# Split products in another order, and constants' products in front of waits

**Profiler page.** One profiled execution on the slowest core, in us unless ns is written; L12 is line 12 of the kernel. 1 busy time (PEld: TensorE's weight loads), 2 busy tenths in 40 slices (PEclk: granted clock), 3 DMA queues, 4 the chain that ended last, 5 costly groups with the idle time before them and its releaser, 6 DMA issues.

```text
span 2462.7 us, 29173 instructions
## 1 busy us (share of the span) xinstructions
PE 2257.6 (92%) x11366; PEld 1050.5 (43%) x11366; DVE 1265.1 (51%) x2492; ACT 1225.5 (50%) x2127; POOL 225.7 (9%) x296
## 2 busy tenths in 40 slices
PE   6989999999899999899999999979996999879994
PEld 2333653444343444344444446533332444533332
DVE  5456646545545546676654594643115644553113
ACT  6543555666556675666664763631115664431112
POOL 0000000000000420000000000011231000011231
PEclk9999999999999999999999999989997999889997
DMA  5220001222222210222213231429984230328995
GB/s 192 86 96 9 1 35 69 103 103 82 94 99 96 103 69 35 86 103 103 82 71 120 88 97 50 199 109 371 401 315 153 74 139 37 155 102 322 397 419 228
DMA packets 68393, 338.17 MB, mean 137 GB/s; under 512 B 12214, under 2 KB 12524, under 8 KB 53900
## 3 DMA queue, kind: packets, MB, share of 16 engines
q1 hardware_dynamic: 50800, 266.10, 28.5%
q0 software_dynamic: 17456, 70.21, 7.5%
HBM read 372.92 MB, written 23.10 MB: 161 GB/s over the span
## 4 chain that ended last, share of the span: by engine, by line
PE 78%; DVE 10%; ACT 7%; issue 3%; DMA 2%; POOL 0%; DVEq 0%; SPq 0%; POOLq 0%; ACTq 0%
PE PB L377 11%; PE PB L379 11%; PE PB L378 11%; PE PB L3168 9%; PE PB L3192 5%; PE PB L1645 3%; PE PB L1647 3%; PE PB L1646 3%; DVE WS L315 2%; PE PB L396 2%; PE PB L398 2%; PE PB L397 2%; ACT junk L256 2%; PE PB L3155 1%; PE PB L824 1%
## 5 line engine op out<-in xcount | busy, mean ns | idle before, releaser
L377 PE MATMUL PB<-AS,WS 128*128 128x512 f16 x1416 | 543.6, 384 | 38.8 <-DVE AS L447 16.3
L378 PE MATMUL PB<-AS,WS 128*128 128x512 f16 x1416 | 543.2, 384 | 0.0
L379 PE MATMUL PB<-AS,WS 128*128 128x512 f16 x1416 | 542.8, 383 | 0.0
L315 DVE SCALAR_TENSOR_TENSOR WS<-raw,sc,WS 128x1024 f16<-128x1024 f32 (+3 forms) x288 | 324.7, 1187 | 92.1 <-ACT WS L302 92.1
L302 ACT ACTIVATE WS<-raw,sc 128x1024 f16<-128x1024 f32 (+3 forms) x288 | 284.2, 1056 | 63.4 <-DVE sc L282 63.4
L256 ACT ACTIVATE junk<-raw 128x1024 f16<-128x1024 f32 (+3 forms) x288 | 280.5, 974 | 9.0 <-ACT junk L425 0.4
L3168 PE MATMUL PB<-T 128*64 128x512 f32 x768 | 234.9, 613 | 14.6 <-issue 12.0
L377 PEld LDWEIGHTS PB<-AS,WS 128*128 128x128 f16 x1416 | 139.4, 98 | 229.2 <-issue 22.1
L379 PEld LDWEIGHTS PB<-AS,WS 128*128 128x128 f16 x1416 | 139.9, 99 | 171.6 <-issue 7.9
L378 PEld LDWEIGHTS PB<-AS,WS 128*128 128x128 f16 x1416 | 139.5, 99 | 164.9 <-issue 6.9
L3253 ACT ACTIVATE T<-PB 128x256 f32<-128x256 f32 x32 | 12.3, 385 | 290.9 <-PE PB L3168 290.9
(11 more groups left out here) (615 smaller groups left out, 3419.7 us busy)
## 6 DMA issues: line engine op xcount, KB each, us to landing
T<-in_moe_up SPq DMA_DIRECT2D x26, 2048.0 KB, 10.0
raw<-in_w_up SPq DMA_DIRECT2D x22, 2048.0 KB, 7.9
T<-in_moe_down SPq DMA_DIRECT2D x26, 1024.0 KB
raw<-in_w_down SPq DMA_DIRECT2D x16, 1408.0 KB, 5.9
raw<-in_w_in_even SPq DMA_DIRECT2D x8, 2048.0 KB, 7.9
raw<-in_w_in_odd SPq DMA_DIRECT2D x8, 2048.0 KB, 7.9
moe_y<-X SPq DMA_DIRECT2D x32, 512.0 KB
WS<-in_moe_up SPq DMA_DIRECT2D x6, 2048.0 KB
```

The costliest lines, as they stand in the source:

```text
L315: e.scalar_tensor_tensor(lo[q], raw[q], s, hi[q], MUL, SUB).then_inc(*k.s("dve_split").up("lo", i, q))
L377: e.matmul(bank, wh[:, q, c, :], act.hi[c], start=c == 0, stop=False)
L378: e.matmul(bank, wh[:, q, c, :], act.lo[c], start=False, stop=False)
L379: m = e.matmul(bank, wl[:, q, c, :], act.hi[c], start=False, stop=c == kt - 1)
```

**Starting point.**

| what | value |
|---|---|
| median of 3 | 2461.0 us (2455.98 to 2462.71) |
| profiled execution | 2464.52 us, span 2462.7 us |
| TensorE (PE) busy | 2257.6 us, 92% |
| VectorE (DVE) busy | 1265.1 us, 51% |
| ScalarE (ACT) busy | 1225.5 us, 50% |
| mean granted clock | 0.962 |
| chain that ended last | PE 78%, DVE 10%, ACT 7%, issue 3%, DMA 2% |

**Computes.**

```python
h = _rmsnorm(x, norm_g)
up = h @ w_up
gate, val = up[..., :D_FF], up[..., D_FF:]
...
return (jax.nn.silu(gate) * val) @ w_down
...
c = jnp.cumsum(jax.nn.log_sigmoid(f_logit.astype(jnp.float32)), axis=1).transpose(0, 2, 1)
```

**Change tried.** In a tile, the products of a channel's hi part come first, and the product with its lo part follows one channel later (in the down product, third in the same channel). The first tile waits for hi parts and lo parts apart. `pe_warm` multiplies a 128 x 128 block of ones by itself, with no reader, at nine places ahead of waits. VectorE reads the forgetting gates' bank right after the stage's input parts, no longer at the second tile.

```diff
+    def hi_ready(self, c):
+        return self.hi_sig.past("hi", self.tag, c) if self.hi_sig else self.ready(c)
...
+    def low(c):
+        if first:
+            w.wait_ge(*act.ready(c))
+        return e.matmul(bank, wh[:, q, c, :], act.lo[c], start=False, stop=c == kt - 1)
+
     for c in range(kt):
         if first:
-            w.wait_ge(*act.ready(c))
+            w.wait_ge(*act.hi_ready(c))
         e.matmul(bank, wh[:, q, c, :], act.hi[c], start=c == 0, stop=False)
-        e.matmul(bank, wh[:, q, c, :], act.lo[c], start=False, stop=False)
-        m = e.matmul(bank, wl[:, q, c, :], act.hi[c], start=False, stop=c == kt - 1)
-    m.then_inc(*sig.up(name, t))
+        e.matmul(bank, wl[:, q, c, :], act.hi[c], start=False, stop=False)
+        if c:
+            low(c - 1)
+    low(kt - 1).then_inc(*sig.up(name, t))
...
+def pe_warm(k, e, out, n):
+    for _ in range(n):
+        e.matmul(out, k.cst("ones"), k.cst("ones"), start=True, stop=True, skip_group_check=True)
...
@@ pe_out
+        if t == 0:
+            pe_warm(k, e, k.PB[OUT_BANKS[0]][:, 0:128], warm)
...
+    if then == "rms":
+        pe_warm(k, e, k.PB[OUT_BANKS[0]][:, 0:128], 13)
@@ even0_pe
+    pe_warm(k, e, PB[0][:, 0:128], 30)
...
-    pe_out(k, e, w, "even0", "w_out_even", k.given_parts("even0", "mix"), "rms", free)
+    pe_out(k, e, w, "even0", "w_out_even", k.given_parts("even0", "mix"), "rms", free, warm=15)
@@ ffn_pe
-    pe_out(k, e, w, m.stage, m.down, m.parts, m.then, free, pe_down)
+    pe_out(k, e, w, m.stage, m.down, m.parts, m.then, free, pe_down, 10)
@@ pe_down
         if first:
-            w.wait_ge(*act.ready(c))
+            w.wait_ge(*act.hi_ready(c))
...
+        if c == EARLY and first:
+            pe_warm(k, e, late[:, 0:128], 6)
         e.matmul(out, wh[:, 0, c, :], act.hi[c], start=c in (0, EARLY), stop=False)
-        e.matmul(out, wh[:, 0, c, :], act.lo[c], start=False, stop=False)
-        x = e.matmul(out, wl[:, 0, c, :], act.hi[c], start=False, stop=c in (EARLY - 1, FF - 1))
+        e.matmul(out, wl[:, 0, c, :], act.hi[c], start=False, stop=False)
+        if first:
+            w.wait_ge(*act.ready(c))
+        x = e.matmul(out, wh[:, 0, c, :], act.lo[c], start=False, stop=c in (EARLY - 1, FF - 1))
@@ even1_dve
     dve_parts(k, e, w, "even1", "x", k.x, k.as_hi, k.as_lo)
+    w.wait_ge(*p.past("fox_f"))
+    e.tensor_scalar(m.c, PB[3][0:8, :], k.col("fox_fb", 0, 0, 8), None, ADD).then_inc(*v.up("fox_z"))
+    w.wait_ge(*v.now())
+    e.tensor_scalar(m.t2, m.c, 0.0, None, MIN).then_inc(*v.up("fox_min"))
...
-        if t == 1:
-            w.wait_ge(*p.past("fox_f"))
-            e.tensor_scalar(m.c, PB[3][0:8, :], k.col("fox_fb", 0, 0, 8), None, ADD).then_inc(*v.up("fox_z"))
-            w.wait_ge(*v.now())
-            e.tensor_scalar(m.t2, m.c, 0.0, None, MIN).then_inc(*v.up("fox_min"))
@@ moe_pe
     ids(0, 0, 1)
+    w.wait_ge(*a.past("row", 3, 1))
+    pe_warm(k, e, PB[0][:, 0:128], 8)
     ids(0, 1, 4)
+    pe_warm(k, e, PB[0][:, 0:128], 18)
     turn(0)
...
     down(NB - 1)
+    w.wait_ge(*v.past("sum", 0))
+    pe_warm(k, e, PB[0][:, 384:512], 16)
     for q in range(4):
+        if q:
+            pe_warm(k, e, PB[0][:, 384:512], 5)
         w.wait_ge(*v.past("z", q))
@@ odd1_pe
+    pe_warm(k, e, PB[0][:, 0:128], 7)
     for h in range(EARLY_HEADS, 8):
         spread(h)
...
-    pe_out(k, e, w, "odd1", "w_out_odd_2", k.given_parts("odd1", "mix"), "mean", free)
+    pe_out(k, e, w, "odd1", "w_out_odd_2", k.given_parts("odd1", "mix"), "mean", free, warm=17)
```

More of the change, by code:

```diff
@@ L139, with __init__ @@
 class Parts:
-    def __init__(self, hi, lo, inv, sig, tag, inv_at):
+    def __init__(self, hi, lo, inv, sig, tag, inv_at, hi_sig=None):
         self.hi, self.lo, self.inv, self.sig, self.tag, self.inv_at = hi, lo, inv, sig, tag, inv_at
+        self.hi_sig = hi_sig
     def ready(self, c):
         return self.sig.past("lo", self.tag, c)
+    def hi_ready(self, c):
+        return self.hi_sig.past("hi", self.tag, c) if self.hi_sig else self.ready(c)
 class Kernel:
@@ L231, in normed_parts @@
         return Parts(self.as_hi, self.as_lo, self.sc[:, 72 + which:73 + which], self.s(f"dve_{stage}"), "norm",
-                     self.s("dve_setup").past("gain"))
+                     self.s("dve_setup").past("gain"), self.s(f"act_{stage}"))
     def given_parts(self, stage, tag):
         sig = self.s(f"dve_{stage}")
-        return Parts(self.as_hi, self.as_lo, self.sc[:, 41:42], sig, tag, sig.past("inv", tag))
+        return Parts(self.as_hi, self.as_lo, self.sc[:, 41:42], sig, tag, sig.past("inv", tag), self.s(f"act_{stage}"))
 def sp_load(k, e, w, i):
@@ L506, in sums_at, with pe_out @@
     return [k.t(38)] + k.x[1:]
-def pe_out(k, e, w, stage, name, act, then, free, tile=pe_tile):
+def pe_out(k, e, w, stage, name, act, then, free, tile=pe_tile, warm=0):
     v, a, p = k.s(f"dve_{stage}"), k.s(f"act_{stage}"), k.s(f"pe_{stage}")
@@ L1385, in ffn_at @@
     sig = k.s(f"dve_{At.stage}")
-    At.parts = Parts(At.hi, At.lo, At.inv[0], sig, "hid", sig.past("inv", "hid", 0))
+    At.parts = Parts(At.hi, At.lo, At.inv[0], sig, "hid", sig.past("inv", "hid", 0), k.s(f"act_ffn{layer}"))
     return At
```

**After the run.** The edit hardly moved the run time (-0.37%).

| what | before | after |
|---|---|---|
| median | 2461.0 us (7 runs, 2455.98 to 2462.77) | 2451.42 us (7 runs, 2447.1 to 2457.91) |
| ratio to before | 1 | 0.9963, 95% interval 0.995 to 0.9975 |
| span of the profiled execution | 2462.7 us | 2452.2 us |
| mean granted clock | 0.962 | 0.979 |

The kernel is faster by 9.6 us by the medians, 0.37% by the ratio. The prediction named 2441 us, 20 us of gain: the direction is right and the size is twice too large.

A forecast was written before the change was run, and what follows sets the result against it. TensorE, busy for 92% of the span, was taken to bound the stretches touched. The terms summed to 23 us, less 3 for constants outlasting their wait: 2441 us, range 2430 to 2454; faster 0.84, the same 0.10, slower 0.06.

The forecast's parts named there:

- The gates' bank: Gates' bank: a wait of 2.6 us ends and the low clock behind it, costing 1.7 us, goes; 4 us.
- The order of the products: Some five starts: one product instead of three behind a first tile's last low part, 0.4 us each; 2 us.
- Constants at attention's output: Attention's output, 336 to 348 us, clock 0.73: 6.5 us at half speed, half lost; counted as 2.5 us.
- Constants at the two feed-forward down stages: Both feed-forward down stages, clock 0.86: each loses 1.7 us to the low clock; 3.4 us gained.
- Constants ahead of an expert stage's first block: Each expert stage: first up product takes 9.10 us, a later one 7.02; with transposes 3 us, twice: 6 us.
- The ends of the expert stages and the last output product: Expert stages' ends and last output product, also at low clock: an estimated 5 us gained.
- The 3 us taken off for constants that outlast their wait: Taken off the sum: constants that begin at half clock last 0.5 us each and may outlast their wait; 3 us.

**Why the prediction was right in direction and twice too large.**

The main cause of the measured 9.6 us is the new order of the products together with the early read of the gates' bank. With the constants (the filler products of ones) taken out and the rest left in, the kernel took 2451.83 us against 2460.22 before, 8.4 us less; the whole change takes 2451.42 us. The early read alone took 2454.6 us, which is 5.6 of the 8.4 us. The prediction had given order and bank 6 us, and the constants 17 us less 3 for overrun, 14 us. The step that failed is that second term: on top of order and bank the constants brought 0.4 us, which the intervals do not tell from nothing. On the old order and with the old read, all of the constants together took 2457.2 us against 2461.6 before, 4.4 us less. So they are not without effect: part of what they gain the order gains as well, and part they give back. That 2451.42 us lies inside the stated range of 2430 to 2454 is owed to order and bank, and not to the constants that the forecast rested on.

- **The gates' bank, forecast 4 us: right.** A wait of 2.6 us ended, and the granted clock behind it went from 0.86 to 1.00; ScalarE's instructions behind it stand 4.4 us earlier, against those ahead of it, in the trace of that edit alone. Its timed 5.6 us has an interval of 2.7 to 8.6.
- **The order of the products, forecast 2 us: right in kind, a little low.** By the medians with and without it, beside the bank's read, it is worth 2.8 us, by intervals that overlap. The prediction counted the two products that no longer stand behind a tile's last low part, 0.4 us at each of five starts. At attention's output alone the order brought 2.1 us. There the first tile no longer waits for a low part: its first product starts 5.3 us behind the start of the last group of products ahead of the wait, where it was 6.1, and the low clock behind it lasts 3.4 us instead of 6.0.
- **Constants at attention's output, forecast 2.5 us: already taken.** Counted from the start of the same group of products, the first tile's last product starts after 14.0 us in the kernel before, 11.9 with the new order and no constants, 11.7 with both, and 11.7 with the constants on the old order. The forecast booked the low clock and the order as two gains, but both are the same 2 us. The 15 constants behind the release of the bank kept the clock at 1.00, which saves half of the 3.4 us at low clock, and delayed by 1.5 us a tile whose first part was there.
- **Constants at the two feed-forward down stages, forecast 3.4 us: the wrong sign.** The forecast took one stage's clock for both and read all of the low clock as lost time. In the second stage it lay in the first tile, and the second tile waited 1.84 us for its weights anyway, so it cost nothing. The constants stand behind the wait for the last hidden part, ahead of ready work, and moved the second tile from 17.95 to 19.56 us behind that wait's end. In the first stage the low clock lay in the second tile and did cost time. There the constants only paid for themselves: the third tile starts 33.9 us behind the wait's end in the kernel before and 33.8 in the change. With these constants alone taken out it starts after 32.2 us, as the low clock then falls on the first tile, which has time to spare. So they cost 1.6 us in each stage against the same kernel without them, which took 2448.97 us, 2.4 us less by intervals that overlap.
- **Constants ahead of an expert stage's first block, forecast 6 us: too few.** They ended 2.5 us before the gathered block came, and the clock fell in that gap: the up product took 8.80 us, where a later one takes about 7. From the products that give the block's rows to the second block it took 21.0 and 20.5 us in the two stages before, and 20.9 and 20.3 after. With 28 constants instead of 18 it took 18.2 and 17.9 us, and the kernel 2445.63 us. So the mechanism was right and the clock worth 2.7 and 2.4 us in the two stages; what failed was the assumption that constants in front of a wait keep the clock up, whatever is left of the wait.
- **The ends of the expert stages and the last output product, forecast 5 us: mostly missing.** From the last down product's last half to the end the kernel takes 39.4 us before (2423.3 to 2462.7), 39.3 after and 39.0 without constants. The 16 constants at the ends of the two stages began at half clock and took 6.5 and 6.1 us, about 0.4 each. Across the last output product ScalarE's instructions moved forward by 4.8 us in the change, by 2.6 without constants and by 1.1 with the bank's early read alone, so about 2.2 us are the constants' in these traces.
- **The 3 us taken off for constants that outlast their wait: too little.** The two down stages alone cost 3.2 us against the same kernel without their constants.

The granted clock that the forecast used was read rightly. Products of one tile start 0.43 us apart at 0.50 and 0.22 apart at 1.00 in these traces, so 0.50 is the lower of TensorE's two levels, 1.2 GHz. The Trainium skill, "TensorE: Matmul & The Clock Gate", section "What's actually happening", says the same: a gate passes half of the pulses or all of them, by how busy the engine has been. The trace agrees on the two levels. The error lay elsewhere, in taking every stretch at the lower level for time on the path.

What stays open: the sum of the constants' terms was measured by whole kernels whose intervals overlap, so 0.4 us on the new order means "not told from nothing". Single traces scatter as well: in the trace of the change 3.4 us of ScalarE's lead over the kernel before go in the middle of the first expert stage, where no edit stands. The terms above are therefore read over one stage or less. Moving the feed-forward constants ahead of their wait was not tried.

**What to carry to other kernels.**

A stretch at half clock cost time here only where the work behind it wasn't waiting for something else: ask what the next tile waits for, before half of the stretch is booked as a gain. Filler products belong in front of the semaphore wait they are to fill, and should last until the awaited data come. Behind a wait they delayed ready work by 1.6 us, and where they ended 2.5 us early the clock fell anyway. Letting the first tile start on the part that is ready first brought about as much at attention's output as keeping the clock up, and costs no extra work.

**What the hardware showed that was not expected.**

- TensorE ran constants without a pause until 1640.87 us and then stood idle for 2.52 us; the clock was 0.50 from 1642.9 on, before the block came. Closing that gap kept it at 1.00.
- A 128 x 128 product of float32 constants takes 0.24 us at full clock (15 in 3.62 us) and about 0.4 in a run that begins at half clock (16 in 6.53 us).
- The clock also fell while TensorE was busy: in the kernel before it read 0.50 from 2113.9 us on, in a stretch of short float32 products that was busy without a gap until 2115.7.
